# Neighbourhood attention weighed with V stationary, and probabilities divided before their transposes

### Which function is being tuned?

```python
s = jnp.einsum('bhcd,bhicjd->bhcij', q_r, k_win).astype(jnp.float32) * scale
s = s + bias.transpose(0, 2, 1, 3)[None]
p = jax.nn.softmax(s.reshape(B, NA_HEADS, GRID_W, kr * NA_COLS), axis=-1)
return jnp.einsum('bhcij,bhicjd->bhcd', p.astype(v_win.dtype), v_win)
...
x = x + jnp.concatenate([o_diff, o_na], axis=-1) @ w_out[l]
```

### What was edited?

The row sum is inverted right after the exponential, and DVE multiplies the whole row of probabilities in SBUF by it (`scale_rows`); `turn(u)` now waits for that. The transposed probabilities get four SBUF buffers in place of two, and a ring of three PSUM banks. `weigh(t)` handles both heads of a query block: V is the stationary operand (128x64), the transposed probabilities (128x128) move, and the two heads write the two halves of the output partitions of one bank. The output is thus already transposed; it is copied once per block into `mixT`, which the `w_out` product reads directly. `mix_turn` and `mix_copy` handle 4 blocks of a token tile instead of 8, with two alternating banks.

```diff
@@ -120,6 +120,7 @@
     return (0, width) if width <= HALF else (HALF - width // 2, width // 2)
 
 
+NA_CHUNKS = -(-(NA_ROWS + 1) * GRID_W // P)
 NA_EDGE = 14 * GRID_W
 NA_TABLE = NA_EDGE + (NA_ROWS + 1) * GRID_W
 
@@ -175,6 +176,10 @@
                 assert at[0] <= total, (at[0], total)
                 return a.rearrange(pattern, **kw) if pattern else a
             return carve
+
+        def na_turned(u, at, n):
+            first = at if u % 2 == 0 else 2 * HALF - P + at
+            return bank(4, 3)[:, first:first + n]
 
         r0, r1, r2 = (arena[:, i * 8192:(i + 1) * 8192] for i in range(3))
         wA = r0.rearrange("p (k g n) -> p k g n", k=KD, g=2)
@@ -189,7 +194,8 @@
         vrows = c(P)
         brows = c(4 * P, "p (a n) -> p a n", a=4)
         lamv = c(4 * HD, "p (a n) -> p a n", a=4)
-        mix = r2.rearrange("p (t n) -> p t n", t=NT)
+        mix = r2[:, 0:4096].rearrange("p (t n) -> p t n", t=NT)
+        mixT = r2[:, 4096:8192].rearrange("p (k n) -> p k n", k=NA_PAIRS)
 
         c = carver(r1, 8192)
         wqkv = c(3 * KD * P, "p (j k n) -> p j k n", j=3, k=KD)
@@ -197,6 +203,7 @@
         xn = c(3 * D, "p (a n) -> p a n", a=3)
         pT2 = xn[:, 0:2, :]
         acomb = xn[:, 2, :]
+        pT4 = xn[:, :, :].rearrange("p a n -> p (a n)")[:, 0:4 * NA_CHUNKS * P].rearrange("p (a n) -> p a n", a=4)
         v_sb = c(S, "p (t n) -> p t n", t=NT)
         c = carver(work, work_len)
         wout_a = c(2 * D, "p (k n) -> p k n", k=2)
@@ -755,23 +762,27 @@
                     chunks = -(-na_window(u // 2)[1] // P)
                     if u == 0:
                         pe.wait_ge(na["proj_copied"], i * COPIES + COPIES)
-                    pe.wait_ge(na["exp"], i * 16 + u + 1)
-                    if u >= 1:
-                        pe.wait_ge(na["turned_copied"], i * 16 + u)
-                    for a in range(chunks):
-                        last = pe.transpose(bank(4, 2)[:, a * P:(a + 1) * P], sp[:, u % 4, a * P:(a + 1) * P], ident[:, :])
+                    pe.wait_ge(na["scaled"], i * 16 + u + 1)
+                    order = list(range(chunks)) if u % 2 == 0 else [*range(1, chunks), 0]
+                    if u >= 2:
+                        pe.wait_ge(na["turned_copied"], i * 16 + u - 1)
+                    for a in order:
+                        if a == order[-1] and u >= 1 and (u % 2 or chunks == NA_CHUNKS):
+                            pe.wait_ge(na["turned_copied"], i * 16 + u)
+                        last = pe.transpose(na_turned(u, a * P, P), sp[:, u % 4, a * P:(a + 1) * P], ident[:, :])
                     last.then_inc(na["turned"], 1)
 
-                def weigh(u):
-                    t, c2 = divmod(u, 2)
+                def weigh(t):
                     first, width, _ = na_window(t)
                     chunks = -(-width // P)
-                    pe.wait_ge(na["turned_copied"], i * 16 + u + 1)
-                    if u >= 2:
-                        pe.wait_ge(na["out_copied"], i * 16 + u - 1)
+                    pe.wait_ge(na["turned_copied"], i * 16 + 2 * t + 2)
+                    if t >= 1:
+                        pe.wait_ge(na["out_copied"], i * NT + t)
                     for a in range(chunks):
-                        last = pe.matmul(bank(6 + u % 2)[:, 0:HD], pT2[:, u % 2, a * P:(a + 1) * P],
-                                         v_sb[:, first // P + a, c2 * HD:(c2 + 1) * HD], start=(a == 0), stop=(a == chunks - 1))
+                        for c2 in range(2):
+                            last = pe.matmul(bank(7)[c2 * HD:(c2 + 1) * HD, 0:P],
+                                             v_sb[:, first // P + a, c2 * HD:(c2 + 1) * HD],
+                                             pT4[:, (2 * t + c2) % 4, a * P:(a + 1) * P], start=(a == 0), stop=(a == chunks - 1))
                     last.then_inc(na["out"], 1)
 
                 scores(0)
@@ -780,18 +791,18 @@
                     turn(u)
                     if u + 2 < 16:
                         scores(u + 2)
-                    if u >= 1:
-                        weigh(u - 1)
-                weigh(15)
-                pe.wait_ge(na["out_copied"], i * 16 + 16)
+                    if u >= 2 and u % 2 == 0:
+                        weigh(u // 2 - 1)
+                weigh(NT - 1)
+                pe.wait_ge(na["out_copied"], i * NT + NT)
 
 
             def mix_turn(t):
                 pe.wait_ge(mixed["scaled"], t + 1)
-                if t >= 1:
-                    pe.wait_ge(mixed["copied"], t)
-                for k in range(KD):
-                    last = pe.transpose(bank(0, 2)[:, k * P:(k + 1) * P], mix[:, t, k * P:(k + 1) * P], ident[:, :])
+                if t >= 2:
+                    pe.wait_ge(mixed["copied"], t - 1)
+                for k in range(DIFF_HEADS):
+                    last = pe.transpose(bank(t % 2)[:, k * P:(k + 1) * P], mix[:, t, k * P:(k + 1) * P], ident[:, :])
                 last.then_inc(mixed["turned"], 1)
 
             def norm1_turn(t):
@@ -809,7 +820,8 @@
                     pe.wait_ge(mixed["added"], t - 1)
                 for n in range(2):
                     for k in range(KD):
-                        last = pe.matmul(bank(4 + 2 * (t % 2) + n), hT[:, k, t * P:(t + 1) * P],
+                        last = pe.matmul(bank(4 + 2 * (t % 2) + n),
+                                         (hT[:, k, :] if k < DIFF_HEADS else mixT[:, k - DIFF_HEADS, :])[:, t * P:(t + 1) * P],
                                          wout[k][:, n * HALF:(n + 1) * HALF], start=(k == 0), stop=(k == KD - 1))
                 last.then_inc(mixed["made"], 1)
                 if t >= 1:
@@ -1138,11 +1150,11 @@
                 project_copy(i, na)
 
                 def copy_turned(u):
-                    if u >= 2:
-                        act.wait_ge(na["out"], i * 16 + u - 1)
+                    if u >= 4:
+                        act.wait_ge(na["out"], i * NT + u // 2 - 1)
                     act.wait_ge(na["turned"], i * 16 + u + 1)
                     w = -(-na_window(u // 2)[1] // P) * P
-                    act.activation(pT2[:, u % 2, 0:w], bank(4, 2)[:, 0:w], ACT.Copy).then_inc(na["turned_copied"], 1)
+                    act.activation(pT4[:, u % 4, 0:w], na_turned(u, 0, w), ACT.Copy).then_inc(na["turned_copied"], 1)
 
                 for u in range(16):
                     width = na_window(u // 2)[1]
@@ -1389,38 +1400,46 @@
                     dve.tensor_scalar(nmax[:, u % 4:u % 4 + 1], rmax[:, u % 4:u % 4 + 1], -1.0, None, ALU.mult).then_inc(na["biased"], 1)
 
                 def invert_sum(u):
-                    dve.wait_ge(na["out"], i * 16 + u + 1)
+                    dve.wait_ge(na["exp"], i * 16 + u + 1)
                     return link.mark(dve.reciprocal(rinv[:, u % 4:u % 4 + 1], rsum[:, u % 4:u % 4 + 1]))
 
-                def normalise(u, inverted):
-                    t, c2 = divmod(u, 2)
+                def scale_rows(u, inverted):
+                    width = na_window(u // 2)[1]
                     link.need(inverted)
-                    dve.tensor_scalar(mix[:, t, bass.ds(HALF + c2 * HD + i * P, HD)], bank(6 + u % 2)[:, 0:HD],
-                                      rinv[:, u % 4:u % 4 + 1], None, ALU.mult).then_inc(na["out_copied"], 1)
+                    dve.tensor_scalar(sp[:, u % 4, 0:width], sp[:, u % 4, 0:width], rinv[:, u % 4:u % 4 + 1], None,
+                                      ALU.mult).then_inc(na["scaled"], 1)
+
+                def out_copy(t):
+                    dve.wait_ge(na["out"], i * NT + t + 1)
+                    dve.tensor_copy(mixT[:, bass.ds(i, 1), t * P:(t + 1) * P].rearrange("p a n -> p (a n)"),
+                                    bank(7)[:, 0:P]).then_inc(na["out_copied"], 1)
 
                 for u in range(16):
                     biased = add_bias(u)
-                    if u >= 3:
-                        inverted = invert_sum(u - 3)
+                    if u >= 1:
+                        inverted = invert_sum(u - 1)
                     negate_max(u, biased)
-                    if u >= 3:
-                        normalise(u - 3, inverted)
-                for u in range(13, 16):
-                    normalise(u, invert_sum(u))
+                    if u >= 1:
+                        scale_rows(u - 1, inverted)
+                    if u >= 4 and u % 2 == 0:
+                        out_copy(u // 2 - 2)
+                scale_rows(15, invert_sum(15))
+                for t in (6, 7):
+                    out_copy(t)
                 link.leave(NA_PAIRS)
 
 
             dve.wait_ge(mixed["sub_rinv"], 1)
 
             def mix_scale(t):
-                v = mix[:, t, 0:DIFF_HEADS * P].rearrange("p (h v) -> p h v", h=DIFF_HEADS)
+                v = mix[:, t, :].rearrange("p (h v) -> p h v", h=DIFF_HEADS)
                 dve.tensor_tensor(v, v, sub_rs.rearrange("p (h t o) -> p h t o", h=DIFF_HEADS, o=1)[:, :, t, :]
```

(13 more changed lines are left out.)

### Where does the old version spend its time?

The page is one execution under the profiler, slowest core; times in us unless marked ns, Lnnn a source line. Parts: engine busy times, 40 slices in busy tenths (PEclk is TensorE's granted clock), DMA queues, the critical chain, the costliest instruction groups (busy, mean ns, idle before and its releaser), DMA issues.

```text
span 2738.3 us, 41763 instructions
## 1 busy us (share of the span) xinstructions
PE 2559.0 (93%) x15033; PEld 1983.3 (72%) x15034; DVE 959.6 (35%) x2249; ACT 523.1 (19%) x1041; POOL 261.3 (10%) x395
## 2 busy tenths in 40 slices
PE   7999999999998959999999999999999999999980
PEld 5766667776655758888877878788778788878760
DVE  3553454433321512332322333232223322323327
ACT  4543453433212400100000001000000000100002
POOL 2000000000000230111000101010001001001005
PEclk9999999999999959999999999999999999999995
DMA  5101121010101144986865989787758876868827
GB/s 185 43 18 40 41 55 46 25 43 22 56 0 66 50 158 167 329 319 222 297 233 207 339 311 324 265 311 260 259 209 314 311 264 229 297 244 296 320 93 307
DMA packets 249821, 518.52 MB, mean 189 GB/s; under 512 B 39536, under 2 KB 65728, under 8 KB 248752
## 3 DMA queue, kind: packets, MB, share of 16 engines
q1 hardware_dynamic: 233920, 483.99, 49.8%
q0 software_dynamic: 15856, 33.94, 3.5%
HBM read 501.71 MB, written 39.78 MB: 198 GB/s over the span
## 4 chain that ended last, share of the span: by engine, by line
PE 90%; DVE 4%; issue 3%; DMA 1%; ACT 1%; POOL 0%; SPq 0%; DVEq 0%; ACTq 0%; POOLq 0%
PE PS L964 38%; PE PS L974 16%; PE PS L675 8%; PE PS L681 4%; PE PS L812 4%; PE PS L983 4%; PE PS L948 2%; DVE xres L1619 2%; PE PS L773 2%; PE PS L721 2%; PE PS L762 1%; PE PS L690 1%; PE PS L688 1%; PE PS L827 1%; PE PS L872 1%
## 5 line engine op out<-in xcount | busy, mean ns | idle before, releaser
L964 PE MATMUL PS<-hT,arena 128*128 128x128 f32 (+2 forms) x8192 | 1051.9, 291 | 14.0 <-issue 14.0
L964 PEld LDWEIGHTS PS<-hT,arena 128*128 128x128 f32 x8192 | 1046.7, 191 | 24.8 <-issue 24.8
L974 PE MATMUL PS<-arena,work 128*128 128x512 f32 x1024 | 450.0, 592 | 0.0
L1205 ACT ACTIVATE hT<-hT 128x192 f32<-128x192 f32 x256 | 92.9, 363 | 1525.0 <-DVE hT L1550 1525.0
L1548 DVE TENSOR_SCALAR hT<-PS,b1T 128x192 f32<-128x192 f32 x256 | 107.0, 418 | 716.9 <-PE PS L964 716.9
L974 PEld LDWEIGHTS PS<-arena,work 128*128 128x128 f32 x1024 | 190.1, 190 | 214.3 <-issue 214.3
L675 PE MATMUL PS<-hT,arena 128*128 128x512 f32 x512 | 221.8, 594 | 11.3 <-ACT work L1118 6.1
L675 PEld LDWEIGHTS PS<-hT,arena 128*128 128x128 f32 x512 | 96.6, 190 | 131.3 <-issue 131.3
L1562 DVE TENSOR_TENSOR hT<-PS,work 128x512 f32<-128x512 f32 x64 | 44.3, 692 | 346.1 <-PE PS L974 346.1
L573 POOL DMA_INDIRECT y_rows<-hT x32 | 33.1, 1035 | 1195.8 <-DVE hT L1569 1108.3
L681 PEld LDWEIGHTS PS<-arena,hT 128*128 128x128 f32 x1024 | 115.6, 192 | 3.8 <-issue 3.8
(11 more groups left out here) (185 smaller groups left out, 2161.4 us busy)
## 6 DMA issues: line engine op xcount, KB each, us to landing
arena<-in_w SPq DMA_DIRECT2D x128, 2048.0 KB, 12.3
arena<-in_w SPq DMA_DIRECT2D x32, 4096.0 KB
work<-in_b SPq DMA_DIRECT2D x32, 512.0 KB, 13.3
arena<-in_w_in SPq DMA_DIRECT2D x24, 512.0 KB, 5.1
arena<-y_rows SPq DMA_DIRECT2D x4, 2048.0 KB, 12.4
work<-y_rows SPq DMA_DIRECT2D x4, 2048.0 KB, 14.1
work<-na_bias SPq DMA_DIRECT2D x4, 1472.0 KB, 6.0
xres<-in_x SPq DMA_DIRECT2D x8, 512.0 KB, 11.7
```

What stands on the lines that cost most here:

```text
L964: last = pe.matmul(bank(m % 2)[:, g * CAP:g * CAP + cols], buf[:, k, g, (m % 4) * P:(m % 4 + 1) * P], xT[:, k, 0:cols], start=(k == 0), st ...
L974: last = pe.matmul(bank(2 + h), actT[:, k, 0:P], wD[:, k, h * HALF:(h + 1) * HALF], start=(k == 0), stop=(k == KF - 1))
L1205: act.activation(ep[:, m % 2, 2, :], ep[:, m % 2, 0, :], ACT.Sigmoid, scale=ALPHA).then_inc(ns["sig"], 1)
```

### What were the times without the change?

| what | us |
|---|---|
| median of 3 timed runs | 2745.45 (2741.4 to 2745.87) |
| the profiled execution, its own time | 2740.07 |
| its span in the profile | 2738.3 |
| PE busy | 2559.0 (93%) |
| DVE busy | 959.6 (35%) |
| ACT busy | 523.1 (19%) |
| chain of work that ended last, share of PE | 90% |
| start of two successive head pairs on that chain | 550.68 and 630.07 |

### What happened to the run time?

Slower: a run takes 2.0% more time than it did.

The changed kernel takes 2797.41 us (median; 2795.0 to 2801.73) against 2744.86 us for the kernel before, timed beside it: 52.55 us more, ratio 1.0195, 95% interval 1.0178 to 1.0213.

A forecast was written before the change was run, and what follows sets the result against it. TensorE set the pace before; after, a closed loop over DVE and TensorE was to bound attention, 3.20 us a wide unit against 2.14. 2745.45 + 58 (four pairs) - 6 (`w_out` stage) = 2797 us, range 2780 to 2815.

The forecast's parts named there:

- the loop: Attention, DVE and TensorE: bias pass, division, transposes and next scores in sequence; 14.5 us a pair, 58 us for four.
- the `w_out` stage: Stage after attention: gives back half of 8.4 us of transposes and part of 2.7 us of waits, about 6 us.
- the saving in weighing: TensorE, `weigh`: two heads side by side halve 18.6 us, at most 9.3 us a pair; expected not to be collected.
- The period: Attention, one 576-key unit: a sum over both engines, 3.20 us against 2.14; 1.04 us more for about 14 of 16 units.
- from the start of the bias pass to the slot where the division stands: DVE, first term of the new period: 1.24 us, read from the old trace (609.45 to 610.69).
- The division itself: DVE, term of the new period: 576 wide, estimated at 0.40 us from 1.16 us for 1920 columns.
- the hand-over to TensorE: From DVE's division to TensorE, term of the new period: about 0.13 us, an estimate.
- transposes and scores: TensorE, term of the new period: 1.25 us, from the old trace (610.16 to 611.41).
- the way back: Handing back from TensorE's scores to DVE's next bias pass, last term of the new period: 0.18 us.
- The rival by which the kernel would have ended at 2710 us: Attention: engines overlap, TensorE sets the period; about 29 us of attention and 6 us of `w_out` go; faster 5%.

### Why was the prediction right in its sum and wrong in its terms?

The prediction was 2797 us, and 2797.41 us was measured. The cause that it named is the one that the runs show; the agreement to half a microsecond is luck, since three terms were off and cancelled: the loop was priced too high, the clock was left out, and the `w_out` stage was priced too high.

**The main cause: a closed loop over two engines.** For each unit (one head of one query block) the division now stands between exponential and transposes; on DVE it comes behind the next unit's bias pass, on TensorE the transposes come ahead of the scores that the following bias pass needs. So bias pass, division, transposes and scores run strictly one after another, 2.96 us for a 576-key unit against 2.14 us. Issuing the scores ahead of the transposes, with every instruction kept, brought the kernel from 2797.41 us to 2739.08 us. The division put alone into the kernel before, with the old weighing, took 2804.78 us, at the same 2.96 us: the attention grew by 59.3 us, against 60.9 us with the whole change.

**That the saving in weighing wouldn't be collected** was right. The two heads in two column halves do take less (20 matmuls in 1.24 us, where 10 took 1.06 us), and TensorE's weighing fell from 18.6 to 10.5 us a pair, but it lies in time in which TensorE waits for DVE: 17.4 us of one pair. Without the division the same matmul form made the attention alone 298.6 us long against 313.6 us before.

**The period was predicted 3.20 us and is 2.96 us.** The failed term is "from the start of the bias pass to the slot where the division stands", taken from the trace as 1.24 us. After, it is 0.90 us. In the kernel before, that slot held a wait: the reciprocal ahead of it needed a weighing that TensorE issued just behind the scores. The rows of the kernel before, within the unit whose bias pass starts at 609.45 us:

```profile
609.10 1.22 PE L773 MATMUL PS<-arena 128*128 128x64 f32 x10
...
610.36 0.16 DVE L1393 RECIPROCAL st<-st 128x1 f32<-128x1 f32 x1
```

The weighing ends at 610.32 us, and the reciprocal starts 0.91 us behind the start of the bias pass; after, where it needs the exponential alone, it starts 0.68 us behind it (649.45 for 648.77). These 0.23 us went with the old slot. The other 0.11 us lie between the reciprocal and the division (0.33 us before, 0.22 us after), and no run shows why. The division itself was under-priced, 0.52 us for an estimate of 0.40 us; the hand-over to TensorE was over-priced, 0.06 us for 0.13; transposes and scores were 1.29 us for 1.25, and the way back 0.19 for 0.18. The measured terms, 0.90 + 0.52 + 0.06 + 1.29 + 0.19, make 2.96 us. At full clock the loop cost 47.0 us over four pairs, where 58 us had been forecast; 0.82 us in 56 units is 45.9 us.

**The granted clock was left out.** TensorE was granted 0.93 of full speed over the stage, where the kernel before had 0.99. At the start of one pair it was busy 2.18 of 6 us, and then granted 0.53 for 9 us; with the scores ahead it was busy 3.90 of the 6 us from 595.3 us on, and granted 1.00. The kernel before, busy 4.05 of the 6 us from 592.7 us on, had a low stretch in one pair too (0.78 over 7.3 us), so how busy it is at the start doesn't settle it alone, and no run here separates the start of a pair from the idle time within its units. Filling the idle time with useless transposes brought the clock to 1.00 and took 12.6 us off the kernel, 13.9 us off the stage. The Trainium skill's page TensorE: Matmul & The Clock Gate, section HAM oscillation — how this bites in real kernels, describes a loop in which TensorE waits between bursts, there for DMA, and so starts them at the low clock; the run with the idle time filled agrees, with 1.00 for 0.93. It was the loop that brought this: with the scores ahead the clock was 1.00 without any fill.

**The `w_out` stage was to give back 6 us and gave 4.5 us.** Of these, 2.1 us lie ahead of its first product, where the chain went from 4.31 to 2.18 us, and 2.35 us behind it. Transposes went from 8.4 to 4.9 us busy, but on the chain of waits eight of them took 0.87 us and four take 0.44 us, and that shows in five of the eight tiles. The forecast had taken busy time, in which overlapping matmuls are counted with their latency, and waits.

So 58 - 6 = 52 us stood for 47.0 + 13.9 - 4.5 = 56.4 us in the traces, which is some 4 us more than the medians differ by. The rival by which the kernel would have ended at 2710 us supposed that the engines overlap despite the order; the loop leaves no room for it. Even with the order mended the kernel took 2739.08 us, since the division is still passed once in two units, and without any division the attention fell by 14.9 us and not by the 29 us of that rival.

### What carries over to other kernels?

Before moving work from behind a step to ahead of it, write down each engine's order and follow one item round: if the moved work stands between a wait and the issue of what the next item needs, its whole path, and not its own 0.5 us, is the period. Look first for a reorder that opens the circle: here the order of two calls on TensorE was worth 58 us, and the new matmul form, without the division, 14.9 us. When a slot's position in an old trace is used for a new schedule, subtract what it waited for there; and where the forecast says that TensorE will idle, give the lower granted clock a term of its own.

### What did the runs show of the hardware that was not expected?

- Work that is thrown away paid: 88 transposes of the identity a pair, placed in idle time, raised the granted clock of the stage from 0.93 to 1.00 and made the kernel 12.6 us faster. The gain was larger than counting slow units on the timeline had given (7 to 10 us, at 0.6 us in 3 to 4 units of a pair).
- Matmuls with 64 stationary columns each, issued in turn to the two column halves, took 62 ns each in f32 with 128 moving columns, where one with 128 stationary and 64 moving columns took 106 ns, and full-width ones with 512 moving columns 108 ns for 128 of them. No run has one half alone.
